# A mixture-of-experts block: one piece of the down projection multiplied unsplit, in full precision

### What does this kernel compute?

```python
def expert_block(args):
    xb, e = args                                   # xb: 128 x 1024
    gu = xb @ w_gate_up[e] + b_gate_up[e]          # 1024 x 2048
    gate, up = jnp.split(gu, 2, axis=-1)
    gate = jnp.minimum(gate, SWIGLU_LIMIT)
    up = jnp.clip(up, -SWIGLU_LIMIT, SWIGLU_LIMIT)
    act = (up + 1.0) * gate * jax.nn.sigmoid(SWIGLU_ALPHA * gate)
    return act @ w_down[e] + b_down[e]             # 1024 x 1024
ys = lax.map(expert_block, (xs, block_expert)).reshape(R, D)
```

### What does the change do?

Piece 20, the first of the down projection's second half, isn't split any more. TensorE multiplies the raw weights (`raw`) by the unrounded activations (`AT4`, a copy of their first 128 columns) in float32, two matmuls in place of six. ScalarE's `high(20)` and VectorE's `low(20)` go, and the split of the second half of the activations covers 384 columns in place of 512. The count of slots is unchanged; piece 27 (the next block's fourth) counts for two. Since TensorE now reads `raw` itself, the load of the second down half waits until the next block's piece 6 has been split, and half of the final reload of `x1` waits for the last product.

```diff
+        AT4 = R[:, 7680:7808]
...
-                sp.wait_ge(lo_done, before * NS + nth(23))
+                sp.wait_ge(lo_done, before * NS + (NS + nth(6)))
                 down(1)
...
-            for b in range(2):
-                sp.dma_start(XR[:, 4 * b:4 * b + 4, :], ...).then_inc(x_again[b], 16)
+            sp.dma_start(XR[:, 0:4, :], ...).then_inc(x_again[0], 16)
             sp.wait_ge(ring_used, total * NS + nth(-1))
+            sp.dma_start(XR[:, 4:8, :], ...).then_inc(x_again[1], 16)
...
+                if s == 20:
+                    pe.wait_ge(lo_done, i * NS + (NS + nth(21)))
+                    for a in range(2):
+                        m = pe.matmul(PS[:, 4 + a, :], AT4, raw[:, s, a * 512:(a + 1) * 512], start=False, stop=False)
+                    m.then_inc(ring_used, 1)
+                    return
...
+                pe.wait_ge(a4_done, i + 1)
+                product(20, i)
                 pe.wait_ge(al_done, i * 2 + 2)
-                for s in range(20, NS):
+                for s in range(21, NS):
                     product(s, i)
...
-                    a.activation(ATh[:, 4 * h:4 * h + 4, :], PS[:, bk, :]..., ACT.Copy).then_inc(ah_done, 1)
+                    if h:
+                        a.activation(AT4, PS[:, bk, 0:P], ACT.Copy).then_inc(a4_done, 1)
+                    a.activation(ATh[:, 5 * h:4 * h + 4, :], PS[:, bk, h * P:512]..., ACT.Copy).then_inc(ah_done, 1)
...
                     for s in range(NS + 2, NS + AHEAD):
-                        high(s, i, e_next)
-                for s in range(20, 22):
-                    high(s, i, e1)
+                        high(s, i, e_next, 1 if s == NS + AHEAD - 1 else 0)
+                high(21, i, e1)
                 act_high(1, 2)
...
-                    v.tensor_tensor(ATl[:, 4 * h:4 * h + 4, :], PS[:, bk, :]...,
-                                    ATh[:, 4 * h:4 * h + 4, :].bitcast(F32), ALU.subtract).then_inc(al_done, 1)
+                    v.tensor_tensor(ATl[:, 5 * h:4 * h + 4, :], PS[:, bk, h * P:512]...,
+                                    ATh[:, 5 * h:4 * h + 4, :].bitcast(F32), ALU.subtract).then_inc(al_done, 1)
...
                 if more:
-                    low(NS + 3, i)
-                low(20, i)
+                    low(NS + 3, i, 1)
                 low(21, i)
                 act_low(1, 2)
```

More of the change, by code:

```diff
@@ L299, in block_kernel @@
         ah_done = sem("ah_done")
+        a4_done = sem("a4_done")
         al_done = sem("al_done")
@@ L474, in _ @@
             sp.wait_ge(lo_done, total * NS + nth(NS - 1))
-            for b in range(2):
-                sp.dma_start(XR[:, 4 * b:4 * b + 4, :], x1_dram[b * 512:(b + 1) * 512, :].rearrange("(t p) d -> p t d", p=P)).then_inc(x_again[b], 16)
+            sp.dma_start(XR[:, 0:4, :], x1_dram[0:512, :].rearrange("(t p) d -> p t d", p=P)).then_inc(x_again[0], 16)
             sp.wait_ge(ring_used, total * NS + nth(-1))
+            sp.dma_start(XR[:, 4:8, :], x1_dram[512:1024, :].rearrange("(t p) d -> p t d", p=P)).then_inc(x_again[1], 16)
             sp.dma_start(bdn[:, :], b_down[0]).then_inc(bdn_in, 16)
@@ L1161, in high @@
             def high(s, i, e1, skip=0):
-                if s % 4 == 0:
+                if s % 4 == 0 or s == 21:
                     a.wait_ge(w_piece[s % NS // 4], e1 * (32 if s % NS < 16 else 16))
@@ L1196, in act_high @@
                     a.wait_ge(ta_ps, i * 2 + (h + 1))
-                    a.activation(ATh[:, 4 * h:4 * h + 4, :], PS[:, bk, :].rearrange("p (k s) -> p k s", k=4), ACT.Copy).then_inc(ah_done, 1)
+                    if h:
+                        a.activation(AT4, PS[:, bk, 0:P], ACT.Copy).then_inc(a4_done, 1)
+                    a.activation(ATh[:, 5 * h:4 * h + 4, :], PS[:, bk, h * P:512].rearrange("p (k s) -> p k s", s=P), ACT.Copy).then_inc(ah_done, 1)
                 for s in range(10, 14):
@@ L1202, in from_sigmoid @@
                 for s in range(14, 20):
-                    high(s, i, e1, 0 if e_next is not None or s < 19 else AHEAD)
+                    high(s, i, e1, 0 if e_next is not None or s < 19 else AHEAD + 1)
                 act_high(0, 6)
@@ L1595, in act_low @@
                     v.wait_ge(ah_done, i * 2 + (h + 1))
-                    v.tensor_tensor(ATl[:, 4 * h:4 * h + 4, :], PS[:, bk, :].rearrange("p (k s) -> p k s", k=4),
-                                    ATh[:, 4 * h:4 * h + 4, :].bitcast(F32), ALU.subtract).then_inc(al_done, 1)
+                    v.tensor_tensor(ATl[:, 5 * h:4 * h + 4, :], PS[:, bk, h * P:512].rearrange("p (k s) -> p k s", s=P),
+                                    ATh[:, 5 * h:4 * h + 4, :].bitcast(F32), ALU.subtract).then_inc(al_done, 1)
                 def glu_sum(h):
@@ L1622, in block @@
                 act_low(0, 6)
-                low(19, i, 0 if more else AHEAD)
+                low(19, i, 0 if more else AHEAD + 1)
                 if more:
```

### Where does the old version spend its time?

The page is one execution under the profiler, slowest core; times in us unless marked ns, Lnnn a source line. Parts: engine busy times, 40 slices in busy tenths (PEclk is TensorE's granted clock), DMA queues, the critical chain, the costliest instruction groups (busy, mean ns, idle before and its releaser), DMA issues.

```text
span 2957.4 us, 36649 instructions
## 1 busy us (share of the span) xinstructions
PE 2574.8 (87%) x11470; PEld 1945.1 (66%) x11470; DVE 2321.2 (78%) x2630; ACT 1776.5 (60%) x2209; POOL 288.3 (10%) x382
## 2 busy tenths in 40 slices
PE   3999777565991699999999999999999999999986
PEld 2367544344451577878787787878887788877762
DVE  6533466544334699999999999999999999999975
ACT  2123321333211578888887888878887788877771
POOL 2000000000004100000000010011000000000006
PEclk8999755777995899999999999999999999999998
DMA  7515000100217596929078547831099265999968
GB/s 290 199 57 209 33 1 13 46 1 1 109 70 201 209 392 250 367 77 348 28 269 341 213 144 282 310 116 35 35 346 395 93 223 214 371 395 395 395 256 303
DMA packets 232990, 593.80 MB, mean 201 GB/s; under 512 B 14752, under 2 KB 16076, under 8 KB 229740
## 3 DMA queue, kind: packets, MB, share of 16 engines
q1 hardware_dynamic: 210672, 521.83, 47.7%
q0 software_dynamic: 22272, 71.36, 6.5%
HBM read 536.46 MB, written 56.69 MB: 201 GB/s over the span
## 4 chain that ended last, share of the span: by engine, by line
PE 33%; DVE 25%; issue 15%; DMA 12%; ACT 11%; POOL 3%; ACTq 1%; SPq 0%; DVEq 0%; POOLq 0%
DMA R<-in_b_gate_up_dram 10%; PE PS L895 10%; DVE Q L1579 10%; ACT Q L1171 6%; PE PS L694 5%; PE PS L864 4%; DVE more_ring L1579 4%; PE PS L619 3%; DVE R L1601 3%; PE PS L674 2%; PE PS L802 2%; ACT more_ring L1171 2%; ACT R L1191 1%; DVE Q L1596 1%; POOL slot_token L559 1%
## 5 line engine op out<-in xcount | busy, mean ns | idle before, releaser
L895 PE MATMUL PS<-Q 128*128 128x512 f32 x4992 | 1211.8, 395 | 8.1 <-DVE Q L1579 4.8
L895 PEld LDWEIGHTS PS<-Q 128*128 128x128 f32 x4992 | 932.8, 189 | 202.5 <-DVE Q L1579 7.5
L1579 DVE TENSOR_TENSOR Q<-W,Q 128x1024 fp32r<-128x1024 f32 x832 | 976.9, 1219 | 69.5 <-ACT Q L1171 69.5
L1171 ACT ACTIVATE Q<-W 128x1024 fp32r<-128x1024 f32 x832 | 828.4, 1050 | 109.8 <-DMA R<-in_b_gate_up_dram 52.9
L895 PE MATMUL PS<-more_ring,Q 128*128 128x512 f32 x2496 | 607.2, 392 | 2.6 <-DVE Q L1596 2.6
L895 PEld LDWEIGHTS PS<-more_ring,Q 128*128 128x128 f32 x2496 | 466.0, 188 | 115.8 <-issue 17.1
L1579 DVE TENSOR_TENSOR more_ring<-W,more_ring 128x1024 fp32r<-128x1024 f32 x416 | 498.1, 1218 | 0.6 <-ACT more_ring L1171 0.5
L1171 ACT ACTIVATE more_ring<-W 128x1024 fp32r<-128x1024 f32 x416 | 426.9, 1053 | 35.0 <-PE PS L895 33.9
L619 PE MATMUL PS<-ident,R 128*128 128x128 f32 x960 | 147.1, 291 | 113.0 <-DMA R<-h_rows,IX 50.4
L619 PEld LDWEIGHTS PS<-ident,R 128*128 128x128 f32 x960 | 119.1, 149 | 152.3 <-issue 77.2
L619 PE MATMUL PS<-ident,W 128*128 128x128 f32 (+1 forms) x288 | 73.3, 383 | 144.6 <-DVE W L1478 86.2
(11 more groups left out here) (205 smaller groups left out, 2119.1 us busy)
## 6 DMA issues: line engine op xcount, KB each, us to landing
W<-in_w_gate_up_dram SPq DMA_DIRECT2D x256, 1024.0 KB, 12.1
W<-in_w_down_dram SPq DMA_DIRECT2D x64, 2048.0 KB, 9.4
R<-in_b_gate_up_dram SPq DMA_DIRECT2D x64, 512.0 KB, 14.3
expert_rows<-R POOLq DMA_DIRECT2D x52, 512.0 KB, 6.6
W<-in_w_ada_dram SPq DMA_DIRECT2D x24, 1024.0 KB, 7.5
expert_rows<-W SPq DMA_DIRECT2D x4, 4096.0 KB, 30.5
W<-in_w_in_dram SPq DMA_DIRECT2D x4, 2048.0 KB, 9.0
W<-in_x_dram SPq DMA_DIRECT2D x3, 2048.0 KB, 12.9
```

Of the source, the lines that this page charges most:

```text
L895: m = pe.matmul(PS[:, 2 * h + a, :], rows[:, k, :], piece[place(s)][:, a * 512:(a + 1) * 512], start=(k == 0 and step == 0), stop=(k == KD ...
L1171: a.activation(hi[place(s)], raw[:, s % NS, :], ACT.Copy).then_inc(hi_done, 1 + skip)
L1579: v.tensor_tensor(lo[place(s)], raw[:, s % NS, :], hi[place(s)].bitcast(F32), ALU.subtract).then_inc(lo_done, 1 + skip)
```

### How long did it take before?

| | before |
|---|---|
| time, median of 3 runs (lowest to highest) | 2957.02 us (2955.45 to 2961.58) |
| the profiled execution, its own time and its span | 2959.03 us and 2957.4 us |
| PE busy | 2574.8 us (87% of the span) |
| VectorE (DVE) busy | 2321.2 us (78%) |
| ScalarE (ACT) busy | 1776.5 us (60%) |
| expert pieces' matmuls (L895), 4992 and 2496 | 1211.8 us and 607.2 us busy |
| low halves (L1579), 832 and 416 | 976.9 us (mean 1219 ns) and 498.1 us |
| high halves (L1171), 832 and 416 | 828.4 us (mean 1050 ns) and 426.9 us |
| full precision matmuls of the output projection (L864), 256 records | 111.1 us (mean 593 ns) |

### What was expected?

The prediction took VectorE to bound an unhindered block before (35.1 of 35.34 us) and TensorE after, at about 34.9 us; 40 blocks at 0.45 us less take 18 us off, giving 2939 us, range 2924 to 2958.

### Faster or slower?

Change in run time: +1.4%.

| | before | after |
|---|---|---|
| time, median (lowest to highest) of 4 runs | 2956.3 us (2955.45 to 2961.58) | 2998.56 us (2990.19 to 3002.59) |
| ratio to before, 95% interval | | 1.0135 (1.011 to 1.0161) |
| the profiled execution, its own time and its span | 2959.03 us and 2957.4 us | 2990.19 us and 2988.6 us |
| first to last store of a block's rows | 1844.2 us | 1881.6 us |
| DVE busy | 2321.2 us | 2264.5 us |

The kernel is slower by 1.35%. The first rows are groups of the page after the change; L904, L1591 and L1182 are the lines of `product`, `low` and `high`. They answer to four of the six groups of that kind in the table of before.

The account below looks back on a forecast made before the run.

Parts of the forecast that it names:

- the later load: Second down load, issued about 3.5 us later: claimed to fall into the DMA's backlog.
- TensorE's time for a block: Unhindered block: 34.7 us of matmuls and transposes, plus 0.38 us, less a 0.25 us wait, about 34.9 us.
- VectorE as the bound of a block whose weights are in time: Unhindered block before the change: VectorE bounds it, by about half a microsecond.
- a sum of 35.1 of 35.34 us: VectorE per unhindered block: 30.6 us of subtractions, sums and token split, plus about 4.5 us of small operations.
- The gain of 0.45 us in such a block: Unhindered block: TensorE becomes the bound at about 34.9 us, 0.45 us less, in 40 blocks 18 us.
- a wait that would go: TensorE's wait for the low half of the activations ahead of piece 20: about 0.25 us, said to go.
- The stated way to the other side: TensorE already the bound: 0.38 us in 40 blocks adds 15 us, 2972 us; slower by over 0.2% had chance 0.15.
- Some 10 to 14: Of 52 blocks, the number said to wait for DMA and gain nothing from the change.

### Why was the prediction wrong?

The prediction was 2939 us (range 2924 to 2958), with a chance of 0.68 for faster. Measured were 2998.56 us, 42 us more than before. Two steps failed: the later load was said to cost nothing, and TensorE's time for a block was summed too low.

**The main cause: a load that came too late, which the prediction put at nothing.** It said that the load of the down projection's second half, issued some 3.5 us later, falls into the backlog of the DMA. It doesn't. Where experts with one block each follow one another the DMA is the bound (394 GB/s, no gap), and any stop of it is lost for good. The kernel before issued that load 4.5 us before the last transfer ahead of it had been seen to land; the change left 0.3 us, and the DMA stood still from 2642.00 to 2643.25 us, around the issue at 2642.26. Over 16 us it ran at 309 GB/s in one block of two, 3.5 us of transfer missed. With nothing but this later load put into the kernel before, it took 2999.68 us (ratio 1.0147, 1.0126 to 1.0167), the whole of the loss. With the load put back early and the full precision product and the rest of the change kept, it took 2943.35 us (0.9959, 0.9944 to 0.9975). Of the 51 distances between stores of finished blocks, 13 carry plus 42 us; the others moved by minus 4.6 us together.

The rows for a better estimate were there: a backlog of 4.5 us, read at the moment when a waiting engine is released, against a delay estimated at 3.5 us. The delay came out at 4.1 us: the load was issued 15.4 us behind the bias loads in place of 11.3. And what is between the two isn't slack: in the kernel after, the rate fell off from 2640.75 us and was nil from 2642.00, while ScalarE, which waited for that last transfer, was released only at 2642.59 us, and the load issued at 2642.26 us moved its first bytes at 2643.25 us. A bound resource has to be costed at its own rate in its own stretch, with its loss counted in full, not as a correction to another engine's sum. The Trainium skill says in "DMA: Bandwidth & Descriptors", section "Anatomy of one DMA — SWDGE (gpsimd) path", that DMA engines don't wait on semaphores, the wait being on the issuing sequencer before dispatch. The traces agree: the eight gate and up loads behind the late one were issued only after it (2643.81 us, 1.55 us behind the issue at 2642.26), though VectorE had done the subtraction that the first of them waits for by 2632.9 us.

**VectorE as the bound of a block whose weights are in time: right.** It was argued from a sum of 35.1 of 35.34 us. With one subtraction cut to 16 columns on VectorE alone the block fell to 34.93 us and the kernel to 2943.64 us (ratio 0.9956, 0.9943 to 0.997); with two matmuls taken from TensorE alone the block stayed at 35.34 us and the kernel at 2955.78 us (ratio 0.9996, 0.9984 to 1.0008).

**The gain of 0.45 us in such a block: wrong, it was nil.** The step that failed is the sum for TensorE. The prediction put matmuls and transposes at 34.7 us, added 0.38 us for full precision, took off 0.25 us for a wait that would go, and had about 34.9 us. The first two terms were right: with VectorE relieved TensorE's timeline has 34.72 us of them, and full precision cost 0.39 us. But the 34.7 us held no wait, so none could come off it, and a wait of 0.21 us ahead of the token transposes stays even when VectorE has less to do. 34.72 + 0.39 + 0.21 = 35.32 us, and 35.34 us is measured. The two slips together, 0.25 and 0.21 us, make up the gain that was forecast. So TensorE took over exactly where VectorE had stood, and a saving of more than 1 us on VectorE bought nothing there. The stated way to the other side, TensorE as the bound before, wasn't what happened either: the loss has nothing to do with the matmuls.

**"Some 10 to 14" blocks wait for DMA and "gain nothing": half right.** In the kernel before, 19 of the 51 distances are over 36.9 us. Within a series of one-block experts they stay at 37.16 us when the load is in time, but the first block of such a series went from 38.18 to 36.78 us. With the load put back, 9.8 of the 10.6 us that the time from first to last store fell by lie in the 13 blocks named above.

On the price of full precision: four records in the trace for two calls, at 13.90 / 32 = 0.43 us each where the fp32r matmul of the same shape costs 0.227 us, so 3.8 times as much a call (0.87 us). The Trainium skill has it as four passes for true FP32 in "FP8 and Floating Point Precision", section "TensorE Precision Notes"; the measured ratio is close to that.

### What carries over to other kernels?

A change that makes one engine read a buffer directly also moves the moment at which the buffer may be refilled; cost that move first in the stretch where the DMA is the bound, by comparing the delay with the time between the next issue and the landing of the last load ahead of it. A delay of 4.1 us against 4.5 us wasn't covered here. Loads behind it in the same queue are delayed too, and splitting the load so that only the part still being read waits gets the loss back (2998.56 to 2943.35 us here). When two engines are both near 99% busy, relieve each alone before trading work between them: the bound is worth only the distance to the next floor, 0.41 us of 1.05 us here. And a wait can be taken off a sum only if the sum holds it.

### What did the runs show of the hardware?

A full precision matmul among fp32r matmuls cost no more than its own rate: 0.39 us over the six it replaced, against 4 x 13.90 / 32 - 1.36 = 0.38 us from stretches of one kind alone. A load issued to a DMA that stood still moved its first bytes 1.0 us later (issue at 2642.26 us, nothing until 2643.25 us). An operation of VectorE with 16 columns in place of 1024, chained between others, took far less than the 1.13 us of the long one: two operations, one long and one short, lasted 1.30 us together, where two long ones last 2.35 us, as VectorE's timeline of the kernel with one subtraction cut to 16 columns shows.

```profile
2483.51 1.30 DVE L1580 TENSOR_TENSOR more_ring<-W,more_ring 128x16 fp32r<-128x16 f32 x2
```
